# One 512-column matmul for both parts of a token sum, and a new order of work in the output projections

### Which function is being tuned?

```python
def swiglu(x, w_gu, w_down):
    a, b = jnp.split(x @ w_gu, 2, axis=-1)
    return (jax.nn.silu(a) * b) @ w_down

def reference(...):
    for i in range(DEPTH):                                   # DEPTH = 2
        x = layer_norm(ALPHA * x + 0.5 * swiglu(x, ffn1_w_gu[i], ffn1_w_down[i]), ln_g[i, 0], ln_b[i, 0])
        if i % N_MIXERS == 0:
            y, qm = gla_mix(x @ gla_w_in[j], ...)            # gated linear attention, chunks of 64
            w_out = gla_w_out[j]
        else:
            y, qm = conv_mix(x @ conv_w_in[j], ...)          # depthwise convolution, width 31
            w_out = conv_w_out[j]
        m = mem_attention(qm, mem, mem_w_kv[i])
        x = layer_norm(ALPHA * x + jnp.concatenate([y, m], axis=-1) @ w_out, ln_g[i, 1], ln_b[i, 1])
        x = layer_norm(ALPHA * x + 0.5 * swiglu(x, ffn2_w_gu[i], ffn2_w_down[i]), ln_g[i, 2], ln_b[i, 2])
    return x
```

### What was edited?

The high and low parts of the token sums become one tensor, and the fifth product takes both as one 512-column moving operand: the high part's product goes to the left half of the bank, the low part's to the right half, and the third matmul (low weights) to the left half. Step 1 then adds the halves in a second VectorE instruction. In the output projections, VectorE reads the second pair's results ahead of the split of the third pair's weights, and TensorE takes both memory parts of the first token half together, ahead of the mixer's parts. In the attention, two blocks of the gates move ahead of a wait.

```diff
-            ("t_hi", [P, 4, 4, HALF], F32R), ("t_lo", [P, 4, 4, HALF], F32R), ("hid", [P, FK, SEQ], F32))
+            ("t_both", [P, 2, 4, 4, HALF], F32R), ("hid", [P, FK, SEQ], F32))
+        t_hi, t_lo = t_both[:, 0, :, :, :], t_both[:, 1, :, :, :]
...
                 elif step == 1:
-                    nc.vector.tensor_copy(p5_copy[:, :], r5).then_inc(part_done, 1)
+                    nc.vector.tensor_copy(p5_copy[:, :], r5).then_inc(fifth_lo, 1)
+                    dve.wait_ge(fifth_lo, q + 1)
+                    nc.vector.tensor_tensor(p5_copy[:, :], bank[b + 1][:, 0:HALF], p5_copy[:, :], ALU.add).then_inc(part_done, 1)
...
             def residual_out(ln, n0):
                 residual_pair(ln, 0, n0 + 3, 1.0, OUT_BANKS[0], scaled=(0,) if ln == LN_CONV_OUT else ())
+                residual_pair(ln, 1, n0 + 4, 1.0, OUT_BANKS[1])
                 split_lo(n0 + 6, 0)
-                residual_pair(ln, 1, n0 + 4, 1.0, OUT_BANKS[1])
...
+            def wide_product(b, w_hi, w_lo, both, start):
+
+                for k in range(4):
+                    nc.tensor.matmul(bank[b][:, :], w_hi[:, k], both[:, :, k], start=(start and k == 0), stop=False,
+                                     skip_group_check=True)
+                    last = nc.tensor.matmul(bank[b][:, 0:HALF], w_lo[:, k], both[:, 0, k], start=False, stop=(k == 3),
+                                            skip_group_check=True)
+                return last
...
-                product(r5, *weight_sum(0), *x_sum(0), True).then_inc(part_mm, 1)
+                wide_product(b + 1, *weight_sum(0), t_both[:, :, 0, :, :], True).then_inc(part_mm, 1)
...
-                        def memory_part(t):
+                        def memory_part(p, t):
...
                         if h == 0:
-                            pe.wait_ge(lo_ready, n0 + 5 + p)
-                            pe.wait_ge(y_evac, Y_BASE[ln] + 2 * p + 2)
-                            memory_part(0)
-                            memory_part(1)
+                            for ahead in range(2 if p == 0 else 0):
+                                pe.wait_ge(lo_ready, n0 + 5 + ahead)
+                                pe.wait_ge(y_evac, Y_BASE[ln] + 2 * ahead + 2)
+                                memory_part(ahead, 0)
+                                memory_part(ahead, 1)
                             pe.wait_ge(lo_ready, n0 + 7 + p)
...
                 else:
+                    gates_of_r(0, 2)
                     pe.wait_ge(pt_evac, 2 * HEADS)
...
             keys_and_att(0)
-            gates_of_r(0, 2)
             outputs(0, 3)
```

More of the change, by code:

```diff
@@ L182, in build @@
         align = sb("align", [P, ALIGN])
-        xhi = sb("xhi", [P, DK, SEQ], F32R)
-        xlo = sb("xlo", [P, DK, SEQ], F32R)
+        x_both = sb("x_both", [P, 2, DK, SEQ], F32R)
+        xhi, xlo = x_both[:, 0, :, :], x_both[:, 1, :, :]
         ex1_hi, ex1_lo, s12_0 = views(
@@ L209, in build @@
         h_hi, h_lo = views(("h_hi", [P, FK, SEQ], F32R), ("h_lo", [P, FK, SEQ], F32R))
-        ex0_hi, ex0_lo, t_hi, t_lo, hid = views(
+        ex0_hi, ex0_lo, t_both, hid = views(
             ("ex0_hi", [P, 3, 4, P], F32R), ("ex0_lo", [P, 3, 4, P], F32R),
-            ("t_hi", [P, 4, 4, HALF], F32R), ("t_lo", [P, 4, 4, HALF], F32R), ("hid", [P, FK, SEQ], F32))
+            ("t_both", [P, 2, 4, 4, HALF], F32R), ("hid", [P, FK, SEQ], F32))
+        t_hi, t_lo = t_both[:, 0, :, :, :], t_both[:, 1, :, :, :]
         *_, s12_1 = views(("h_hi_7", [P, FK, SEQ], F32R), ("h_7", [P, FK - 2, SEQ], F32), ("s12_1", [P, 2, 4, P], F32))
@@ L322, in build @@
             sem(n) for n in ("w_sum", "ex_hi_ready", "ex_lo_ready", "part_mm", "part_done", "t_sum", "t_hi_ready", "t_ready"))
+        fifth_lo = sem("fifth_lo")
         conv_evac, glu_done, taps_done, conv_pad, tap_split, cin_hi_done, cin_done = (
@@ L2018, in product @@
                 return last
+            def wide_product(b, w_hi, w_lo, both, start):
[5 more added lines that the diff above has]
+                return last
             def seven_products(f, i, g):
                 q, b = summed(f, i, g), 4 * g
-                r1, r5 = bank[b][:, 0:HALF], bank[b + 1][:, HALF:SEQ]
+                r1 = bank[b][:, 0:HALF]
                 r6, r3 = bank[b + 2][:, 0:HALF], bank[b + 3][:, HALF:SEQ]
@@ L2181, in out_halves @@
                             if h:
-                                memory_part(t)
+                                memory_part(p, t)
                             for k in range(B_K):
```

### Where does the old version spend its time?

One profiled execution on the slowest core, in us unless ns is written; L12 is line 12 of the kernel. 1 busy time (PEld: TensorE's weight loads), 2 busy tenths in 40 slices (PEclk: granted clock), 3 DMA queues, 4 the chain that ended last, 5 costly groups with the idle time before them and its releaser, 6 DMA issues.

```text
span 2025.7 us, 33884 instructions
## 1 busy us (share of the span) xinstructions
PE 2007.7 (99%) x13253; PEld 1839.4 (91%) x13253; DVE 1355.1 (67%) x1851; ACT 811.9 (40%) x1165; POOL 816.3 (40%) x575
## 2 busy tenths in 40 slices
PE   9999999999999999999999999999999999999998
PEld 9899998888988999999899999989887799999887
DVE  4477774554425768887466888746899986777646
ACT  5433351263433354444234444423353434434422
POOL 1588830044423357880015877001100435887000
PEclk9999999999999999999999999999999999999999
DMA  7533332332212235453232545323544222332222
GB/s 253 208 125 124 124 130 91 113 102 67 84 32 73 96 103 164 147 166 107 92 103 94 166 145 166 107 95 101 187 125 177 83 97 92 104 104 93 86 96 99
DMA packets 227015, 239.10 MB, mean 118 GB/s; under 512 B 5935, under 2 KB 219309, under 8 KB 225132
## 3 DMA queue, kind: packets, MB, share of 16 engines
q1 hardware_dynamic: 225196, 234.63, 35.2%
q10 hardware_dynamic: 1728, 3.21, 0.5%
HBM read 215.80 MB, written 22.02 MB: 117 GB/s over the span
## 4 chain that ended last, share of the span: by engine, by line
PE 89%; DVE 4%; POOL 3%; ACT 2%; issue 2%; DMA 1%; DVEq 0%; SPq 0%; ACTq 0%; POOLq 0%
PE bank L1879 12%; PE bank L1881 12%; PE bank L1880 12%; PE bank L2015 11%; PE bank L2017 11%; PE bank L2016 11%; PE bank L1890 3%; PE bank L1891 3%; PE bank L1892 3%; PE bank L1969 1%; ACT whi L712 1%; DVE wlo L1191 1%; PE bank L1974 1%; PE bank L2339 1%; PE bank L2338 1%
## 5 line engine op out<-in xcount | busy, mean ns | idle before, releaser
L712 ACT CAST whi<-raw 128x2048 fp32r<-128x2048 f32 (+3 forms) x190 | 322.8, 1699 | 866.2 <-POOL scratch L596 435.0
L1191 DVE TENSOR_TENSOR wlo<-raw,whi 128x2048 fp32r<-128x2048 f32 (+2 forms) x164 | 360.9, 2200 | 232.9 <-ACT whi L712 232.7
L573 POOL TENSOR_TENSOR tiny<-tiny 128x2 f32<-128x2 f32 (+1 forms) x13 | 9.4, 726 | 567.1 <-DVE tiny L1471 567.1
L536 POOL TENSOR_TENSOR wlo<-raw,whi 128x256 fp32r<-128x256 f32 x128 | 101.5, 829 | 300.4 <-DVE wlo L1191 176.2
L592 POOL TENSOR_TENSOR raw<-raw 128x512 f32<-128x512 f32 x72 | 217.2, 3017 | 0.0
L1879 PE MATMUL bank<-h_hi,whi 128*128 128x512 f32 x528 | 207.1, 392 | 0.0
L1881 PE MATMUL bank<-h_hi,wlo 128*128 128x512 f32 x528 | 205.5, 389 | 0.0
L1880 PE MATMUL bank<-h_lo,whi 128*128 128x512 f32 x528 | 205.5, 389 | 0.0
L596 POOL TENSOR_TENSOR scratch<-raw,s 128x512 f32<-128x512 f32 x72 | 152.9, 2124 | 53.7 <-DVE ex_lo L1198 53.7
L2015 PE MATMUL bank<-t_hi,ex_hi 128*128 128x256 f32 x576 | 164.0, 285 | 1.5 <-DVE bank L1250 0.9
L2015 PE MATMUL bank<-t_hi,whi 128*128 128x256 f32 x576 | 163.7, 284 | 1.7 <-DVE bank L1258 1.7
(11 more groups left out here) (376 smaller groups left out, 5807.9 us busy)
## 6 DMA issues: line engine op xcount, KB each, us to landing
raw<-in_ffn_w_gu_dram SPq DMA_DIRECT2D x88, 1024.0 KB, 4.9
raw<-in_ffn_w_down_dram SPq DMA_DIRECT2D x32, 896.0 KB, 4.6
raw<-in_ffn_w_down_dram SPq DMA_DIRECT2D x32, 512.0 KB, 3.4
raw<-in_gla_w_in_dram SPq DMA_DIRECT2D x14, 1024.0 KB, 5.1
early_raw<-in_conv_w_in_dram SPq DMA_DIRECT2D x18, 512.0 KB, 4.2
lo_scratch<-early_lo SPq DMA_DIRECT2D x18, 512.0 KB, 3.3
diag_scratch<-diag_tmp SPq DMA_DIRECT2D x8, 1024.0 KB, 7.8
raw<-in_conv_w_in_dram SPq DMA_DIRECT2D x16, 512.0 KB, 5.1
```

The lines of the kernel that those rows point to most:

```text
L536: last = nc.gpsimd.tensor_tensor(to[:, k, :], whole[:, k, :], high[:, k, :].bitcast(F32), ALU.subtract)
L712: nc.scalar.copy(whi[:, s, 0:kc, 0:width], raw[:, s, 0:kc, 0:width]).then_inc(hi_ready, 1)
L1191: nc.vector.tensor_tensor(wlo[:, s, 0:kc, 0:width], raw[:, s, 0:kc, 0:width], whi[:, s, 0:kc, 0:width].bitcast(F32), ALU.subtract).then_in ...
```

### What were the times without the change?

| | |
|---|---|
| time, median of 3 runs | 2028.52 us (2028.18 to 2030.37) |
| the profiled execution: time, span | 2027.72 us, 2025.7 us |
| granted TensorE clock, mean | 0.998 of full speed |
| busy: TensorE, its weight loads, VectorE, ScalarE, GpSimd | 99%, 91%, 67%, 40%, 40% |
| chain that ended last: TensorE, VectorE, GpSimd, ScalarE | 89%, 4%, 3%, 2% |
| VectorE idle before step 1 and step 2 of a combination (at 887.67 and 889.11 us) | 0.52 us, 1.01 us |
| VectorE, time of steps 0 to 3 | 0.42 to 0.43 us each |
| TensorE in the third and fourth pair's halves (L1890), waits for VectorE's L1346 | 2.5 us in 2 waits |

### Faster or slower?

New time over old: 1.0036, so close to no change.

The changed kernel takes 2035.43 us (median of 7 runs, 2034.89 to 2036.9) against 2028.18 us before (7 runs, 2027.02 to 2030.37): ratio 1.0036, 95% interval 1.0025 to 1.0047, which is 7.25 us slower. The profiled execution has a span of 2033.6 us, 7.9 us longer.

A forecast was written before the change was run, and what follows sets the result against it. The prediction took TensorE, busy for 99% of the span, to bound the kernel. Its terms, -4.0 - 1.2 + 8.0 = +2.8 us, gave 2031.3 us, range 2026.5 to 2035.0.

The forecast's parts named there:

- the first term: Fifth product: two 256-column matmuls become one of 512 columns, 288 x 0.014 us, 4.0 us saved.
- the second: Attention: the moved gates cover a TensorE wait, 1.2 us saved.
- the third: Output projections: TensorE waits for VectorE's reading and the later splits, about 4 us lost in each, 8.0 us in all.
- GpSimd's split would take between 6.5 and 8.15 us: Attention's output projection: GpSimd's split of the fourth pair's weights takes 6.5 to 8.15 us, ending near 685 us.
- the added VectorE instruction costs nothing: Fifth product: the added instruction, about 0.4 us, fits into VectorE's 1.01 us of idle time before step 2.
- without the projections' loss: Output projections: if their forecast waits did not come, 2022 us would be left.

### Why was the prediction wrong?

The prediction was 2031.3 us, a difference of +2.8 us; it became +7.25 us, 2035.43 us, just above the range (2026.5 to 2035.0). It was the sum of three terms: a shorter fifth product, -4.0; a covered wait in the attention, -1.2; two longer output projections, +8.0. The loss came as forecast; the gain of the first term did not come, and that of the second was lost again.

The main cause of the measured outcome is the third. With the new order of the two output projections alone the kernel took 2036.18 us against 2028.73 us, 7.45 us slower, which is the whole loss. The memory part of the fourth column pair needs the accumulators of the second pair; before, the third pair's mixer part lay in between. Now TensorE stands for 3.31 us (attention) and 1.86 us (convolution) until VectorE has read them, VectorE's split of the third pair's weights into high and low parts comes behind that reading, and GpSimd's split of the fourth pair's weights, released by VectorE's, ends at 684.46 us in the attention where it ended at 678.66 us. This term was right in mechanism and size: forecast as a wait of 3.5 us and a loss of 4 us per projection, measured +4.18 and +3.70 us between the same matmuls. (It read the start of the first memory part before as 667.4 us; the trace has 667.62, which moves nothing.) The mechanism was tested: with TensorE's wait filled with idle matmuls its clock stayed at 1.00 in the attention's projection, and the kernel was no faster (2037.77 us), as it then waited 1.75 us for GpSimd; with GpSimd's split halved as well it took 2032.69 us, and that wait was gone. What was not forecast is that the granted clock falls behind such a wait (0.55 to 0.59 from 672 to 680 us). In the attention TensorE, slowed by it, reached the fourth pair's mixer part 0.35 us after GpSimd's split had ended, and in the convolution 0.72 us before; so each of the two hid the other, and that the size came out in spite of the clock is luck.

That GpSimd's split would take between 6.5 and 8.15 us held (7.48 and 7.43 us). VectorE's two-input instructions of 0.69 us take 1.11 to 1.22 us while it runs, and GpSimd's subtraction of one block up to 1.19 us in place of 0.73. The Trainium skill, "SBUF — State Buffer", section "Who interferes with whom", says that the two engines share one pair of memory ports under an exclusive lock; the trace agrees in kind, with each of the two longer while both run.

The step that failed is the first term. It read "two 256-column matmuls become one of 512 columns, 288 times 0.014 us" (0.013 us and 3.7 us by the steps that it names), with the 0.227 us of a 512-column matmul taken from a row of its like in the down projection. In the fifth product, where it alternates with a 256-column one, it takes 0.236 us and its neighbour 0.118 us: 0.354 us for the pair in place of 3 x 0.12 = 0.360 us, so 288 x 0.006 = 1.7 us is all that there was to save (2.1 us by the undisturbed product, 1.41 against 1.44 us). The Trainium skill, "TensorE: Matmul & The Clock Gate", section "Back-to-back issue gap", gives columns / 2.4 + 2.5 ns for an isolated matmul's gap; by it the pair would save 2.5 ns and the kernel an estimated 0.7 us. The steps here are longer than by that formula (120 ns for 256 columns against its 109), and the saving lies between it and the forecast. Of the 1.7 us, 0.3 us arrived in the profile, less than the same layers differ between profiles of one product (1.3 us): layers 1, 2 and 4 gained 0.15 to 0.66 us, and layer 3 lost 1.11 us to waits for VectorE (2.0 us for step 0, before 0.9 us). The fifth product alone took 2029.13 us against 2028.73 us, ratio 1.0002 (0.9993 to 1.0011), so the forecast gain of 4.0 us is excluded. Why the alternating matmul is longer stays open; with both parts side by side in memory the steps were the same 0.236 and 0.118 us.

That the added VectorE instruction costs nothing, since it lies in idle time, was borne out in so far as that idle time fell from 18.9 to 11.6 us in one layer and was still ended by TensorE. Without the instruction the kernel's ratio was 0.9994 (0.9985 to 1.0003), which overlaps that of the kernel with it. A price of a microsecond is not excluded: TensorE's waits for step 0 add up to 1.5 to 2.0 us in the three profiles with the instruction and to at most 0.9 us in the five without.

The second term's step held, but its gain did not last. The wait is gone, and TensorE was 2.13 us ahead of the kernel before at 608 us, 1.5 us of it from the gates. At the start of the projection 0.58 us of the lead were left. In between lie 32 one-column matmuls and the gates behind them; the granted clock there was 0.84 and 0.50 over 612 to 620 us, where before it was 1.00 and 0.91:

```profile
612.00:616.00 4.00, 4.00 (x31) 3.92 (x30) 0.00 (x0) 2.03 (x3) 0.00 (x0) 0.84 0.00 0
616.00:620.00 4.00, 4.00 (x12) 3.34 (x13) 0.17 (x1) 0.00 (x0) 2.69 (x1) 0.50 0.02 4
```

That these rows of the changed kernel are where the gain went is read from one profile. In the run with the fifth product alone the clock stayed at 1.00 over the same 8 us, with the old order of the gates, and it fell elsewhere (0.88 over 430 to 450 us). Over 612 to 628 us the granted clock averaged 0.79 in the changed kernel, and 0.89 or 1.00 in the seven profiles with the old order, which speaks for the gates' move; the move was not run alone, so that it causes the deeper fall is not shown.

One figure of the prediction does not follow from its terms: without the projections' loss they leave 2028.5 - 4.0 - 1.2 = 2023.3 us, or 2020.8 us with the 2.5 us of old waits gone too, not 2022.

### What carries over to other kernels?

When a consumer is moved ahead, follow what its producer delays in turn: here one swap on VectorE, which was not the bottleneck, moved the chain of splits in each of two projections by some 6 us, and the TensorE work that had lain between was the cover for it. A matmul's price is to be read from a place with the same neighbours; a saving of about 0.01 us per step, multiplied by 288, was wrong by more than half. Two limits that end at nearly the same time hide each other: taking away the low clock by filling the wait gained nothing, taking away GpSimd's late split as well gave 3.5 us.

### What was not expected of the hardware?

The granted TensorE clock fell to 0.55 to 0.59 in the 8 us that held a wait of 3.31 us and the work after it, and to 0.66 from 1636 to 1640 us, behind the 1.86 us wait in the other projection. In these profiles the length of the wait does not settle it. In the kernel before, TensorE's wait of 1.83 us in the attention's projection was followed by 1.00. With the fifth product alone and the same old order of the projections, a wait of 1.8 us there was followed by 0.57:

```profile
680.00:684.00 4.00, 4.00 (x36) 4.00 (x35) 3.72 (x8) 0.72 (x2) 0.00 (x0) 1.00 0.74 254
...
680.00:684.00 4.00, 4.00 (x24) 4.00 (x23) 3.93 (x7) 0.19 (x1) 0.07 (x1) 0.57 0.69 228
```

The first row is the kernel before, the second the fifth product alone. That fall cost TensorE 1.8 us (37.15 us for the projection's halves, 35.36 before), as much as the whole saving of the fifth product, so a single profile does not show a gain of that size. A 512-column matmul stepped 0.227 us among its like and 0.236 us beside 256-column ones, which in turn stepped 0.118 us in place of 0.120 us, whatever the layout of its operand.
